# Gate low-rank features in four partition groups, and constant products behind three norms

## What was changed

- The products of the gate's further 32 features are made four times, into partitions 0, 32, 64 and 96 of one bank; the weights are the same in all four. The sigmoid then goes over 128 partitions in place of 32.
- The second weights of these 32 features stand four times in the table that the host lays out. Each of the four second products of a group takes its weights and its hidden features from another group of 32 rows. Their number and their outputs are as before.
- `keep_clock(n)` makes n products of two constant 128x128 tables into bank 7, which nobody reads: 16, 28 and 13 of them behind the sums of norms 0, 1 and 2. Three further constant products stand behind the first ones of the kernel.

```diff
+            def keep_clock(n):
+
+                for _ in range(n):
+                    pe.matmul(PS[:, 7, 0:P], same_head[:, :], ones_d[:, :], start=True, stop=True)
+
             def layer_norm(l):
...
                     mm = pe.matmul(PS[:, 1, cols], ones_d[:, :], sq[:, k, cols], start=k == 0, stop=k == KC - 1)
                 mm.then_inc(ln_pe[l], 1)
+                if l < 3:
+                    keep_clock((16, 28, 13)[l])
...
+            for i in range(3):
+                pe.matmul(PS[:, 7, 0:256], onehot[0:33, 0:P], onehot[0:33, 0:256], start=True, stop=True)
             pe.wait_ge(s_line, 3)
...
                 pe.wait_ge(mixed, k + 1)
-                for c0, n, b in ((128, 128, 2), (256, 32, 3)):
-                    mm = pe.matmul(PS[0:n, b, 0:T], lora1[:, k, c0:c0 + n], mix_g[:, k, :],
+                pe.matmul(PS[:, 2, 0:T], lora1[:, k, 128:256], mix_g[:, k, :], start=k == 0, stop=k == KC - 1)
+                for q in range(4):
+                    mm = pe.matmul(PS[32 * q:32 * q + 32, 3, 0:T], lora1[:, k, 256:288], mix_g[:, k, :],
                                    start=k == 0, stop=k == KC - 1)
             mm.then_inc(l1_ps, 1)
...
                     for j in range(4):
-                        pe.matmul(PS[:, (i + j) % 8, 0:T], g2[0:32, 1, P * (m + j):P * (m + j + 1)],
-                                  hidden[0:32, 2, :], start=False, stop=True).then_inc(l2_ps, 1)
+                        pe.matmul(PS[:, (i + j) % 8, 0:T], g2[32 * j:32 * j + 32, 1, P * (m + j):P * (m + j + 1)],
+                                  hidden[32 * j:32 * j + 32, 2, :], start=False, stop=True).then_inc(l2_ps, 1)
...
-            act.activation(hidden[0:32, 2, :], PS[0:32, 3, 0:T], ACT.Sigmoid).then_inc(l1_kept, 1)
+            act.activation(hidden[:, 2, :], PS[:, 3, 0:T], ACT.Sigmoid).then_inc(l1_kept, 1)
...
-    lora2[:, 1], lora2[0:32, 2] = rwkv_g2[0][0:P], rwkv_g2[0][P:]
+    lora2[:, 1], lora2[:, 2] = rwkv_g2[0][0:P], np.tile(rwkv_g2[0][P:], (4, 1))
```

## What the kernel has to compute

```python
def layer_norm(x, g, b):
    mu = jnp.mean(xf, axis=-1, keepdims=True)
    var = jnp.mean(jnp.square(xf - mu), axis=-1, keepdims=True)
    y = (xf - mu) * lax.rsqrt(var + LN_EPS) * g + b
...
D_GATE_LORA = 160
...
def rwkv7_time_mix(...):
    xx = jnp.pad(x, ((0, 0), (1, 0), (0, 0)))[:, :-1] - x
    xw = x + xx * mu[1]
    xa = x + xx * mu[4]
    xg = x + xx * mu[5]
    w = -jax.nn.softplus(-(w0 + jnp.tanh(xw @ w1) @ w2)) - 0.5     # w1: 1024 x 64
    a = jax.nn.sigmoid(a0 + (xa @ a1) @ a2)                        # a1: 1024 x 64
    g = jax.nn.sigmoid(xg @ g1) @ g2                               # g1: 1024 x 160, g2: 160 x 1024
...
for i in range(DEPTH):
    h = layer_norm(ALPHA * h + y_mixer, ...)
    h = layer_norm(ALPHA * h + y_ffn, ...)
```

## Baseline

| what | before |
|---|---|
| time, median of 3 runs (lowest to highest) | 1667.61 us (1664.87 to 1669.52) |
| profiled execution: its own time, its span | 1664.0 us, 1662.1 us |
| TensorE products, busy | 1602.5 us (96%) |
| VectorE busy | 1292.2 us (78%) |
| ScalarE busy | 1000.7 us (60%) |
| chain that ended last | TensorE 74%, VectorE 2%, ScalarE 1%, issue 1% |
| mean granted TensorE clock | 0.983 of full speed |

### Its profile

One profiled execution on the slowest core, in us unless ns is written; L12 is line 12 of the kernel. 1 busy time (PEld: TensorE's weight loads), 2 busy tenths in 40 slices (PEclk: granted clock), 3 DMA queues, 4 the chain that ended last, 5 costly groups with the idle time before them and its releaser, 6 DMA issues.

```text
span 1662.1 us, 29746 instructions
## 1 busy us (share of the span) xinstructions
PE 1602.5 (96%) x12006; PEld 1262.6 (76%) x12006; DVE 1292.2 (78%) x1274; ACT 1000.7 (60%) x1043; POOL 127.5 (8%) x148
## 2 busy tenths in 40 slices
PE   7999999979999998999999999999999999999997
PEld 6679999949889976777776776776777777777775
DVE  4756554477834476798998998998998998998996
ACT  4755443336422234677777777777777777776774
POOL 3330001200035412000000000000000000000000
PEclk9999999989989998999999999999999999999999
DMA  9533446403300012599999999999999999999991
GB/s 261 203 120 140 170 172 244 175 26 132 123 3 4 4 39 98 212 371 372 360 362 373 356 373 373 355 365 377 355 369 368 360 370 371 358 368 371 359 370 55
DMA packets 60914, 425.39 MB, mean 256 GB/s; under 512 B 6999, under 2 KB 8135, under 8 KB 10104
## 3 DMA queue, kind: packets, MB, share of 16 engines
q1 hardware_dynamic: 58776, 416.52, 66.3%
q0 software_dynamic: 2016, 7.13, 1.7%
HBM read 422.28 MB, written 1.12 MB: 255 GB/s over the span
## 4 chain that ended last, share of the span: by engine, by line
PE 74%; DVE 2%; ACT 1%; issue 1%; POOL 0%; ACTq 0%; DVEq 0%
PE PS L569 56%; PE PS L889 6%; PE PS L570 5%; PE PS L1140 1%; PE PS L908 1%; PE PS L917 1%; PE PS L1070 1%; DVE arena L1514 1%; PE PS L620 0%; PE PS L1103 0%; PE PS L1104 0%; PE PS L1034 0%; PE PS L880 0%; PE PS L1006 0%; PE PS L823 0%
## 5 line engine op out<-in xcount | busy, mean ns | idle before, releaser
L1514 DVE TENSOR_TENSOR w_lo<-ring,w_hi 128x2048 fp32r<-128x2048 f32 x391 | 895.9, 2293 | 172.3 <-ACT w_hi L1441 86.1
L1441 ACT ACTIVATE w_hi<-ring 128x2048 fp32r<-128x2048 f32 x334 | 641.0, 1919 | 264.3 <-PE PS L569 239.0
L569 PE MATMUL PS<-w_hi,x_hi 128*96 128x512 f32 x896 | 353.8, 395 | 0.7 <-ACT x_hi L1433 0.7
L569 PE MATMUL PS<-w_hi,x_lo 128*96 128x512 f32 x896 | 352.5, 393 | 0.0
L569 PE MATMUL PS<-w_lo,x_hi 128*96 128x512 f32 x896 | 243.0, 392 | 0.0
L1207 ACT ACTIVATE w_hi<-ring 128x2048 fp32r<-128x2048 f32 x55 | 105.3, 1915 | 155.8 <-issue 83.2
L569 PEld LDWEIGHTS PS<-w_lo,x_hi 128*96 128x96 f32 x896 | 144.6, 161 | 62.1
L569 PEld LDWEIGHTS PS<-w_hi,x_lo 128*96 128x96 f32 x896 | 144.8, 162 | 58.3
L569 PEld LDWEIGHTS PS<-w_hi,x_hi 128*96 128x96 f32 x896 | 144.6, 161 | 58.0 <-ACT x_hi L1433 1.0
L569 PE MATMUL PS<-w_hi,hid_hi 128*96 128x512 f32 x444 | 175.1, 394 | 0.0
L569 PE MATMUL PS<-w_hi,hid_lo 128*96 128x512 f32 x444 | 174.5, 393 | 0.0
(11 more groups left out here) (284 smaller groups left out, 2038.3 us busy)
## 6 DMA issues: line engine op xcount, KB each, us to landing
ring<-in_slabs SPq DMA_DIRECT2D x394, 1024.0 KB, 4.9
arena<-in_lora POOLq DMA_DIRECT2D x1, 1152.0 KB, 5.6
h<-in_h SPq DMA_DIRECT2D x2, 544.0 KB, 5.1
arena<-bias_lines POOLq DMA_DIRECT2D x1, 1056.0 KB, 19.4
arena<-bias_lines POOLq DMA_DIRECT2D x1, 1040.0 KB, 24.3
ring<-in_slabs SPq DMA_DIRECT2D x4, 256.0 KB, 7.3
arena<-in_lora POOLq DMA_DIRECT2D x1, 1024.0 KB, 10.9
out<-h SPq DMA_DIRECT2D x4, 256.0 KB, 2.2
```

Source lines behind the costliest of these rows:

```text
L569: return pe.matmul(out, x, w, start=start, stop=stop) if tokens_stay else \
L1441: act.activation(w_hi[:, n % 2, :], ring[:, n % SLOTS, :], ACT.Copy).then_inc(hi_set, 1)
L1514: tt = lambda o, a, b, op=ALU.mult: dve.tensor_tensor(out=o, in0=a, in1=b, op=op)
```

## Measured

The kernel needs nearly the same time, 0.46% less.

| | before | after |
|---|---|---|
| time, median of 10 runs (lowest to highest) | 1667.79 us (1663.95 to 1671.73) | 1659.38 us (1656.90 to 1665.91) |
| profiled execution: its own time, its span | 1664.0 us, 1662.1 us | 1658.26 us, 1656.5 us |
| mean granted TensorE clock in it | 0.983 | 0.990 |

The ratio of the times is 0.9954, with a 95% interval of 0.9942 to 0.9967: 7.7 us less, 5.5 to 9.7. The two profiled executions lie 5.6 us apart, because one execution of a kernel differs from the next by several microseconds; so a stage is compared here by its own length, not by where it stands in the span.

A forecast was written before the change was run, and what follows sets the result against it. TensorE was taken to set the pace, resuming at half clock after idling behind norms. Savings of 3.7, 3.0, 1.5 and 0.8 us sum to 9.0, less 0.8 for losses: 1659.4 us forecast, range 1654.5 to 1667.0.

The forecast's parts named there:

- Norm 1: Gate's first products and those of w and a: full clock ends them near 355.4 instead of 359.1, 3.7 us saved.
- Four products into 32 partitions: Gate's further 32 features: four products into 32 partitions each were assumed to overlap, as two into 64 do elsewhere.
- the way to slower: Four-partition gate products do not overlap: 19.6 us at full clock, about 1670 us in all; chance of slower 0.05.
- The second products: Gate's further second products: 0.55 us per group of four from four row groups instead of 2.03, 3.0 us saved.
- Norm 2: Eight products behind this norm: 3.7 us at full clock instead of 5.30, which ScalarE lets through, 1.5 us saved.
- Norm 0: Products behind this norm: no gain, since the last remainder ends at 133.78 and already paces them.
- The start: Some 14 products at the kernel's start run 0.23 us apart instead of 0.125 after idling; 0.8 us saved.
- its allowance for losses: 0.8 us allowed for losses in later stages, which are serial behind the change and TensorE-bound.

The follow-up runs named there:

- the low-rank part alone: Kernel before plus the gate's four partition groups and four row groups, without any constant products; 1666.86 us beside 1668.02, ratio 0.9988 (0.9972 to 1.0003).

## Review

### Why the prediction was right or wrong

The forecast was 1659.4 us, and 1659.38 was measured. The sign and the causes held, but one large term was mis-sized, a small one was not there, and a gain behind the router was left out.

**The main cause.** Two things made the kernel faster, and they act side by side. TensorE no longer resumes at half clock behind norms 1 and 2: with the constant products alone, the gate's first products and those of w and a behind norm 1 fell from 16.02 to 13.71 us, the router's behind norm 2 from 5.23 to 3.55 and the gather of the experts behind it from 14.02 to 13.30, and the kernel took 0.9970 of its time (0.9958 to 0.9983), 5.0 us less. And the gate's further second products run side by side from four row groups: with the low-rank part alone the stretch that holds them fell from 13.37 to 11.00 us, and the kernel took 0.9988 of its time (0.9972 to 1.0003), 2.0 us less, which the time alone does not tell from nothing. Together 7.0, and 7.7 us (5.5 to 9.7) were measured with both. By the stretches the clock gives 2.3 + 1.7 + 0.7 = 4.7 us and the low-rank part 2.4, so more of the gain is the clock; by the times alone the two intervals overlap.

**Norm 1, forecast 3.7 us: the step that failed in size.** The forecast let the gate's 16 first products run at 0.49 us each once the clock was full, 7.8 us in all, so that the products of w and a would wait for VectorE. At a granted clock of 1.00 they took 0.61 us each, 9.8 us, in the kernel with constant products alone; in the changed kernel they and the products of w and a together save 2.1 us. The 0.49 us was taken from the sums of the norms, whose weights all have 128 columns. Here a product with 128 columns of weights and one with 32 take turns. With all weights 128 columns wide the products came 0.46 us apart, the products of w and a did wait for VectorE, and the stretch took 12.55 us: then 3.5 us are saved, nearly the forecast. (That kernel makes one product over 128 of the gate's features in place of the four of 32, so it no longer computes the gate and tells of the timing alone.) Whether narrow weights without a change of width cost as much was not run; in the mixed stream the distances from a wide product to a narrow one, 0.65 us, and back, 0.60, were both longer than 0.46. So the mechanism was right, and the price of a product that follows one of another width was wrong. The half clock was worth 12.13 - 9.8 = 2.3 us here and not 12.13 - 7.8 = 4.3. The trace of the kernel before showed this price already. Its gate products, by stretch (length, then busy time and records of products and of weight loads, then the granted clock):

```profile
343.09:349.06 5.97, 5.97 (x12) 1.98 (x13) 0.58 0.01 3
349.06:355.20 6.14, 6.14 (x21) 2.17 (x20) 1.00 0.00 0
```

Six of the sixteen products fill the first stretch, mostly at half clock; the other ten ran at full clock before the change too and took 6.14 us, 0.61 each. The forecast read the whole 12.13 us as half clock.

**Four products into 32 partitions overlap.** The forecast assumed it, and named the opposite as the way to slower (1670 us). It held: at full clock a chunk of 128 input features takes 1.25 us with the four and 1.23 with the one that they replace.

**The second products, forecast 3.0 us, measured 2.4.** Four of them take 0.67 us instead of the 0.55 forecast; before it was 2.03. The Trainium skill, "TensorE: Matmul & The Clock Gate", section "Part 3: Packing small matmuls", gives a measured speed-up of 3.07 for four row groups at 32 rows each and 512 columns; here, with 272 columns, it is 2.03 / 0.67 = 3.0, so this trace agrees. The rest of the shortfall is a wait of 0.34 us in the last products of w and a, which now come before VectorE has copied their banks out (2.44 us instead of 2.10, with two waits for those copies). This saving was the same 2.36 to 2.37 us with and without the constant products, so it does not depend on them.

**Norm 2, forecast 1.5 us, measured 1.7.** The router's eight products take 3.5 us instead of 5.2. The forecast let later stages only follow; but the gather of the experts just behind started at half clock before (a mean of 0.50 over its first 4.5 us, 0.62 with the change). From first to last product it took 13.9 to 14.0 us in the three profiled kernels without constant products behind the norms and 12.9 to 13.5 in the four with them, 0.8 us less in the changed kernel, and from there to the end it is 988.6 us with and without the change.

**Norm 0, forecast nothing: it held.** After the change the products there start at the fast spacing and wait for the remainders, one chunk every 0.83 us. From the sums of norm 0 to those of norm 1 it is 212.0 us with the constant products and 212.0 to 212.6 without.

**The start, forecast 0.8 us: not there.** The kernel with only the three products at the start took 1.0007 of its time (0.9996 to 1.0017), and the changed kernel took 0.9958 without them and 0.9954 with them; these times hardly exclude 0.8 us, but the trace shows that the step behind it fails. The forecast took it that a filled gap keeps the clock at full; there, the products behind the filled gap started 0.23 us apart as before, and the constant products themselves took 0.97 us each, where sums over as many columns take 0.47 at full clock. TensorE was slow in the gap already, so filling it kept no fast pace.

**The sum.** The stretches that the change touches are 2.1 + 2.4 + 1.7 = 6.2 us shorter, and the gather behind the router 0.8: 7.0. The forecast had 8.2 after its allowance for losses, and the time shows 7.7 (5.5 to 9.7). The 7.0 lies within that; whether the other 0.7 us are anything was not settled. The stages that the change leaves alone vary by more: from the first slab products of the time mixing to the sums of norm 2 the profiled executions took between 264.4 and 269.1 us, in no order that goes with the change, but in step with the granted clock, from 0.97 in the shortest to 0.95 in the longest. That the forecast met the measured time to a tenth is therefore partly luck: it gave norm 1 and the start 2.4 us too much and the second products 0.6, left out 0.8 behind the router, and took off 0.8 for losses that no run shows.

### What to carry to other kernels

Where an engine sits idle behind a norm or another short chain, look at the granted clock of the products that follow: here constant products in the gap cost nothing that can be seen, as they ended before the real work came, and gave back the half-clock part, but only where those products, and not the engine that feeds them, set the pace (norms 1 and 2 here, not norm 0). Small products from the same rows of the array can be made from several row groups if their inputs are laid there, and laying them there cost next to nothing here, where the products that do it overlap as well (1.25 us per chunk for 1.23). A product's price must be read from one with the same neighbours: a row with the same shape but other weights around it was 0.12 us too cheap here, while the right price stood in the part of the same stretch that ran at full clock.

### What the runs showed of the hardware that had not been expected

- Products of 272 columns in fp32 start 0.46 us apart when all their weights have 128 columns, and 0.61 us apart on average when weights of 128 and of 32 columns take turns, both at a granted clock of 1.00. The narrower weights were the slower choice in this stream.
- The granted clock can miss the start of a kernel. In the changed kernel, the table of stretches says 1.00 (the third number from the right) while the slab products started 0.23 us apart, the slow spacing (0.125 later):

```profile
10.50:17.40 6.90, 5.88 (x26) 5.91 (x27) 3.44 (x5) 4.58 (x7) 2.91 (x3) 1.00 1.03 430
```

- One execution can lose several microseconds in a stage that the change doesn't touch. From 36 to 117 us, in attention, the granted clock was 1.00 in the profiled execution with the low-rank part alone and 0.87 in that with the constant products alone; norm 0's first sums stood at 117.1 and at 123.0 us. The tables of stretches of the two, in this order:

```profile
36.00:117.00 81.00, 73.58 (x591) 59.74 (x592) 57.44 (x141) 52.03 (x176) 28.82 (x23) 1.00 0.51 169
```

```profile
36.00:117.00 81.00, 75.97 (x545) 59.63 (x546) 52.94 (x138) 49.89 (x173) 24.59 (x19) 0.87 0.46 157
```
